# Weight loads tied to matmuls, norm roots on GpSimd, and a new order of norms, V tiles and the last head in a fused decoder layer

**Profiler page.** The page is one execution under the profiler, slowest core; times in us unless marked ns, Lnnn a source line. Parts: engine busy times, 40 slices in busy tenths (PEclk is TensorE's granted clock), DMA queues, the critical chain, the costliest instruction groups (busy, mean ns, idle before and its releaser), DMA issues.

```text
span 2407.7 us, 32141 instructions; the slowest of 8 cores (2389.7 to 2407.7 us)
## 1 busy us (share of the span) xinstructions
PE 2270.4 (94%) x11524; PEld 1051.0 (44%) x11524; DVE 1098.9 (46%) x1876; ACT 609.0 (25%) x1044; POOL 513.8 (21%) x612
## 2 busy tenths in 40 slices
PE   3999999987999999989999999999999979999999
PEld 1444444433444444434444544444444434434444
DVE  1264544455534444454444444666434434454444
ACT  2501111132010111245676665211122211111110
POOL 2300201134201220133544535210011221020100
PEclk8999999999999999999999999999999989999999
DMA  9932713359536651474242535831111442150302
GB/s 184 169 47 36 100 23 53 53 145 205 85 48 87 88 93 48 101 145 59 33 47 37 56 40 78 117 37 26 49 48 49 105 80 27 14 83 10 53 36 105
DMA packets 260586, 174.48 MB, mean 72 GB/s; under 512 B 172112, under 2 KB 239824, under 8 KB 258512
## 3 DMA queue, kind: packets, MB, share of 16 engines
q0 software_dynamic: 152336, 135.82, 34.9%
q1 hardware_dynamic: 108096, 36.62, 8.0%
HBM read 221.56 MB, written 20.97 MB: 101 GB/s over the span
## 4 chain that ended last, share of the span: by engine, by line
PE 84%; DMA 6%; ACT 2%; issue 2%; DVE 2%; POOL 2%; SPq 1%; another core or an unknown queue 0%; DVEq 0%; ACTq 0%; POOLq 0%
PE ps L214 84%; DMA Dw<-ffn_w_gate 2%; DMA C<-C 1%; SPq L214 1%; ACT Dw L214 1%; ACT C L214 1%; DMA A<-xo 1%; POOL C L214 1%; DMA B<-C 1%; DVE A L214 1%; DMA B<-B 1%; DMA B<-Dw 0%; POOL rstd L214 0%; ACT A L214 0%; DMA A<-Dw 0%
## 5 line engine op out<-in xcount | busy, mean ns | idle before, releaser
L214 PE MATMUL ps<-B,Dw 128*128 128x512 bf16 x6144 | 1391.8, 384 | 40.5 <-DVE E L214 20.2
L214 PEld LDWEIGHTS ps<-B,Dw 128*128 128x128 bf16 x6144 | 600.7, 99 | 759.1 <-issue 83.4
L214 DVE TENSOR_TENSOR A<-ps,A 128x512 f32<-128x512 f32 (+2 forms) x768 | 480.5, 644 | 184.1 <-PE ps L214 177.4
L214 ACT ACTIVATE E<-ps 128x512 f32<-128x512 f32 x296 | 176.2, 596 | 1316.6 <-PE ps L214 1276.3
L214 PE MATMUL ps<-Dw,E 128*128 128x512 bf16 x2048 | 467.8, 380 | 29.1 <-DVE A L214 27.1
L214 DVE TENSOR_TENSOR E<-ps,E 128x512 bf16<-128x512 f32 (+1 forms) x288 | 199.0, 691 | 649.1 <-PE ps L214 642.0
L214 PEld LDWEIGHTS ps<-Dw,E 128*128 128x128 bf16 x2048 | 195.4, 98 | 285.0 <-issue 62.4
L214 ACT ACTIVATE Dw<-ps 128x512 bf16<-128x512 f32 (+2 forms) x280 | 163.3, 588 | 259.9 <-PE ps L214 256.7
L214 POOL DMA_DIRECT2D Dw<-ffn_w_gate x70 | 51.6, 737 | 451.6 <-PE ps L214 451.6
L214 POOL TENSOR_TENSOR Dw<-Dw,E 128x512 bf16<-128x512 bf16 x96 | 110.7, 1153 | 142.9 <-ACT Dw L214 142.7
L214 PE MATMUL ps<-B,C 128*128 128x512 bf16 x512 | 121.0, 379 | 0.0
(11 more groups left out here) (88 smaller groups left out, 1086.8 us busy)
## 6 DMA issues: line engine op xcount, KB each, us to landing
Dw<-ffn_w_down POOLq DMA_DIRECT2D x66, 256.0 KB, 10.5
Dw<-w_in POOLq DMA_DIRECT2D x60, 256.0 KB, 5.8
Dw<-ffn_w_gate POOLq DMA_DIRECT2D x56, 256.0 KB, 8.6
Dw<-ffn_w_up POOLq DMA_DIRECT2D x56, 256.0 KB, 10.5
C<-w_ada POOLq DMA_DIRECT2D x24, 512.0 KB, 8.1
A<-xo POOLq DMA_DIRECT2D x4, 2048.0 KB, 11.3
x1s<-A POOLq DMA_DIRECT2D x4, 2048.0 KB, 7.2
A<-x1s POOLq DMA_DIRECT2D x4, 2048.0 KB, 8.7
```

What stands on the lines that cost most here:

```text
L214: ins = getattr(engine, name)(*a, **kw)
```

**Old kernel.**

| what | value |
|---|---|
| median of 3 runs | 2414.03 us (2408.94 to 2418.44) |
| the profiled execution | 2409.29 us |
| its span, slowest core | 2407.7 us (cores: 2389.7 to 2407.7) |
| granted TensorE clock, cores | 0.978 to 0.985 of full speed |
| PE busy | 2270.4 us (94%) |
| PE weight load busy | 1051.0 us (44%) |
| DVE busy | 1098.9 us (46%) |
| ACT busy | 609.0 us (25%) |
| POOL busy | 513.8 us (21%) |
| DMA | 174.48 MB, mean 72 GB/s |

**Reference program.**

```python
def layer(x, c):                       # x (2, 8192, 1024), weights float32
    sh1, sc1, gt1, sh2, sc2, gt2, sh3, sc3, gt3 = split(silu(c) @ w_ada + b_ada, 9)
    h = rms_norm(x, norm_ffn1) * (1 + sc1) + sh1
    x = x + 0.5 * gt1 * ((silu(h @ f1_gate) * (h @ f1_up)) @ f1_down)      # DFF = 2816
    h = rms_norm(x, norm_mix) * (1 + sc2) + sh2
    x = x + gt2 * mixer(h)
    h = rms_norm(x, norm_ffn2) * (1 + sc3) + sh3
    return x + 0.5 * gt3 * ((silu(h @ f2_gate) * (h @ f2_up)) @ f2_down)

def mixer(h):
    q, k, v, u, B, C, g_attn, g_conv = split(h @ w_in)      # q, k, v: 3 groups x 4 heads x 128
    q, k = rms_norm(q, q_norm), rms_norm(k, k_norm)         # per head
    # group g attends causally to keys at distances 0, d, ..., 128 d, with d = 1, 4, 16;
    # the three groups of a head slot are merged with weights ~ their softmax denominators
    y_attn = merged_attention(q, k, v) @ w_attn_branch
    y_conv = (B * conv3(C * u)) @ w_conv_branch             # causal, depthwise
    return (sigmoid(g_attn) * y_attn + sigmoid(g_conv) * y_conv) @ w_out
```

**Change tried.** Every weight load of the FFN beyond a stage's first piece depends on the matmul recorded last before it (`P.last`), and the planned hold after a norm's roots is 14 us, where it was 8. The roots' first step runs on Pool, as the second did. The own tokens' norms in the first FFN start at a planned delay of 20 us, where it was 11, and their modulation 16 us after the scaling, where it was 11. The last norm before the attention is modulated 18 us after its scaling instead of 8, and in three parts. A small activation with the Ln table is put in before the last down projection of the first FFN. In the first head the last V tile is projected and turned ahead of the last q and k tiles; a short V tile no longer flushes the pending q/k sums. The last head but one is no longer finished before the convolution begins, and the last one is finished one channel block later; for that a convolution accumulator, two mask tables and a load of gate weights move.

```diff
@@ -11,6 +11,7 @@
 ALU = mybir.AluOpType
 
 EPS = 1e-6
+HOLD = 14.0
 D = 1024
 KC = 8
 DFF = 2816
@@ -338,7 +339,8 @@
         for _, c in list(rhs.ap)[1:]:
             cols_ *= c
         P.t += max(cols_ / 2400.0, 0.027)
-        return P.op("pe", "matmul", out, lhsT=lhsT, rhs=rhs, start=start, stop=stop)
+        P.last = P.op("pe", "matmul", out, lhsT=lhsT, rhs=rhs, start=start, stop=stop)
+        return P.last
 
     def turn(out, in_, chan):
         return P.op("sp", "dma_start_transpose", out=out, in_=in_, chan=chan)
@@ -363,8 +365,8 @@
     def load_x(src_d, tg):
         P.op("pool", "dma_start", out=xbuf[:, 4 * tg:4 * tg + 4, :], in_=src_d[:, 4 * tg:4 * tg + 4, :], chan=("xg", tg))
 
-    def wide_load(dst, src, chan):
-        return P.op("pool", "dma_start", out=dst, in_=src.rearrange("(k p) n -> p k n", p=128), chan=chan)
+    def wide_load(dst, src, chan, after=()):
+        return P.op("pool", "dma_start", out=dst, in_=src.rearrange("(k p) n -> p k n", p=128), chan=chan, after=after)
 
     slots = [Dw[:, s * 12288:(s + 1) * 12288] for s in range(2)]
 
@@ -374,19 +376,23 @@
                 b[:, 8192:12288].rearrange("p (j n) -> p j n", j=4))
     SV = [slot_views(s) for s in range(2)]
 
-    def load_gu(w, s, j0, nj):
+    def here(paced):
+
+        return (P.last,) if paced else ()
+
+    def load_gu(w, s, j0, nj, paced=True):
 
         n = nj * 128
         for q in range(4):
             for j, nm in ((0, "wg"), (1, "wu")):
                 yield from quiet()
-                wide_load(SV[s][j][:, 2 * q:2 * q + 2, 0:n], w[j][q * 256:(q + 1) * 256, j0 * 128:j0 * 128 + n], (nm, s, q))
+                wide_load(SV[s][j][:, 2 * q:2 * q + 2, 0:n], w[j][q * 256:(q + 1) * 256, j0 * 128:j0 * 128 + n], (nm, s, q), here(paced))
                 yield 3.4
 
-    def load_d(w, s, j0, nj):
+    def load_d(w, s, j0, nj, paced=True):
         for j in range(nj):
             yield from quiet()
-            wide_load(SV[s][2][:, j:j + 1, :], w[2][(j0 + j) * 128:(j0 + j + 1) * 128, :], ("wd", s, j))
+            wide_load(SV[s][2][:, j:j + 1, :], w[2][(j0 + j) * 128:(j0 + j + 1) * 128, :], ("wd", s, j), here(paced))
             yield 3.4
 
     def run(gen):
@@ -483,7 +489,7 @@
 
     def roots(tg, ss):
         c0 = ss * NT + 4 * tg
-        ts(out=rstd[:, c0:c0 + 4], in0=ssb[:, c0:c0 + 4], scalar1=1.0 / D, scalar2=EPS, op0=ALU.mult, op1=ALU.add)
+        ts("pool", out=rstd[:, c0:c0 + 4], in0=ssb[:, c0:c0 + 4], scalar1=1.0 / D, scalar2=EPS, op0=ALU.mult, op1=ALU.add)
         tt("pool", out=rstd[:, c0:c0 + 4], in0=rstd[:, c0:c0 + 4], in1=mhalf[:], op=ALU.pow)
 
     def scaled(tg, xns, ss, i, other):
@@ -519,7 +525,7 @@
             if before is not None:
                 before()
             roots(tg, ss)
-            L.hold = max(L.hold, P.t + 8.0)
+            L.hold = max(L.hold, P.t + HOLD)
             for i in range(4):
                 scaled(tg, xns, ss, i, "dve" if hurry else "pool")
                 for ap, k0, k1 in xns[i].parts:
@@ -531,7 +537,7 @@
         def rest(self, acol, scol, post, dst, hurry):
             for c in range(KC):
                 m = modulated(dst[:, c, :], dst[:, c, :], c, acol, scol, "dve")
-                if c in (2, 5) and not hurry:
+                if c in (2, 5):
                     yield 1.0
             if post is not None:
                 yield 3.0
@@ -603,7 +609,7 @@
             tt(out=wd[:, j, :], in0=wd[:, j, :], in1=gtrows[:, gi, :], op=ALU.mult)
             yield 2.5
 
-    def ffn(passes, pre, post, head=None, flip=0, gates=None, each=None, late=None):
+    def ffn(passes, pre, post, head=None, flip=0, gates=None, each=None, late=None, last=None):
 
         seq = []
         for pi, (w, gi) in enumerate(passes):
@@ -622,11 +628,11 @@
             pi, q, w, gi, j0, nj = seq[p]
             s = (p + flip) % 2
             if what == 0:
-                ups[p] = L.spawn("up", load_gu(w, s, j0, nj))
+                ups[p] = L.spawn("up", load_gu(w, s, j0, nj, p > 0))
                 if p == 0:
                     L.finish(ups[p])
             else:
-                now = load_d(w, s, j0, nj)
+                now = load_d(w, s, j0, nj, p > 0)
                 if p == 0:
                     run(now)
 
@@ -677,6 +683,8 @@
                     L.finish(ups[units[i + 1].p])
                 pre(units[i + 1])
                 gu(units[i + 1], [0])
+            elif last is not None:
+                last()
             if u.tg == 0 and u.p in downs:
                 L.finish(downs[u.p])
             down(u, each if u.p == len(seq) - 1 else None)
@@ -703,7 +711,7 @@
     load_x(xh_d, 3)
     wide_load(blk[2], wada_d[:, 2 * D:3 * D], "blk2")
     P.op("pool", "dma_start", out=brow, in_=bada_d[2 * D:3 * D].rearrange("(o n) -> o n", o=1), chan="brow")
-    run(load_d(f1, 0, *PIECES[0]))
+    run(load_d(f1, 0, *PIECES[0], False))
     n1[0, 0] = None
     n1[0, 1] = L.spawn("n1", norm_pe(1, xn_b, 0, 0, 8), 6.5)
     n1[0, 2] = L.spawn("n1", norm_pe(2, xn_b, 0, 0, 8))
@@ -742,14 +750,14 @@
 
             def mid():
                 load_x(xo_d, tg)
-                n1[1, tg] = Norm("n1", 11.0, tg, xn_b, 2, 0, 8)
+                n1[1, tg] = Norm("n1", 20.0, tg, xn_b, 2, 0, 8, settle=16.0)
 
             def put(m):
                 P.op("pool", "dma_start", out=h2s_d[:, :, tk], in_=hss[tg % 2], chan=("h2s", tg))
             n2[0, tg] = Norm("n2", 1.5, tg, xn_a, 1, 16, 24, mid, put, hss[tg % 2], False, 15.0, before)
         else:
             P.op("pool", "dma_start", out=x1s_d[:, 4 * tg:4 * tg + 4, :], in_=xbuf[:, 4 * tg:4 * tg + 4, :], chan=("x1s", tg))
-            n2[1, tg] = Norm("n2", 0.0 if tg == 3 else 1.5, tg, xn_c[tg % 2], 3, 16, 24, None, None, None, tg == 3, 8.0 if tg == 3 else 11.0)
+            n2[1, tg] = Norm("n2", 0.0 if tg == 3 else 1.5, tg, xn_c[tg % 2], 3, 16, 24, None, None, None, tg == 3, 18.0 if tg == 3 else 11.0)
 
     h2h = C[:].rearrange("p (b k t) -> p b k t", b=4, k=KC)
 
@@ -788,7 +796,10 @@
         if u.pi == 1 and u.tg == 0:
             ring_load()
 
-    ffn([(f1, 0), (f1, 0)], pre, post_all, None, 0, gates)
+    def log_table():
+        act(out=xch[:, 2:3], in_=cols[:, 57:58], func=AF.Ln)
+
+    ffn([(f1, 0), (f1, 0)], pre, post_all, None, 0, gates, last=log_table)
 
     oc = [A[:, 8192 + tb * 6144:8192 + (tb + 1) * 6144] for tb in range(4)]
     oT = [o[:, 0:2048].rearrange("p (h t) -> p h t", h=4) for o in oc]
@@ -804,7 +815,8 @@
     sqb = [Dw[:, 11264 + i * 512:11264 + (i + 1) * 512] for i in range(2)]
     rrb = [Dw[:, 9216 + i * 1024:9216 + (i + 1) * 1024].bitcast(F32) for i in range(2)]
     tt(out=qk[:, 2:3], in0=qk[:, 0:1], in1=qk[:, 1:2], op=ALU.mult)
-    MT = {key: E[:, o:o + 512] for key, o in (((2, 2), 0), ((1, 1), 512), ((1, 0), 1024), ((0, 1), 6176), ((0, 0), 6688))}
+    MT = {key: E[:, o:o + 512] for key, o in (((2, 2), 0), ((1, 1), 6176), ((1, 0), 6688))}
+    MT.update({key: Dw[:, o:o + 512] for key, o in (((0, 1), 23552), ((0, 0), 24064))})
 
     def mask_tables():
 
@@ -867,8 +879,9 @@
                     else:
                         tt(out=dst, in0=shape(pss[pb][:, 0:ncols]), in1=shape(rr[:, 0:ncols]), op=ALU.mult)
                 return put
-        flush()
-        fins[0] = new
+        if kind != "v" or ncols > 128:
+            flush()
+            fins[0] = new
 
     def flush():
         puts = fins[1:]
@@ -981,8 +994,7 @@
                 ring_load()
                 ring_load()
             seq = [own(kind, tb) for tb in (0, 1, 2) for kind in "vqk"] + [halo(kind, x) for x in hg for kind in "vk"]
-            seq += [lambda: v_turn(0, NH[g], Vb), rest] + [own(kind, 3) for kind in "vqk"]
-            seq += [lambda: v_turn(16, 16, Vb)]
+            seq += [lambda: v_turn(0, NH[g], Vb), rest, own("v", 3), lambda: v_turn(16, 16, Vb), own("q", 3), own("k", 3)]
         else:
             seq = []
             for tb in range(4):
@@ -1010,10 +1022,10 @@
 
     wg_all = C[:].rearrange("p (o k n) -> p o k n", o=2, k=KC)
     wide_load(wg_all[:, 0], win_d[:, 7680:8704], "wga")
-    wide_load(wg_all[:, 1], win_d[:, 8704:9728], "wgc")
     xc = E[:, 0:4128].bitcast(F32).rearrange("p (n q) -> p n q", n=16)
     ctmp = [E[:, 4128 + i * 1024:4128 + (i + 1) * 1024].bitcast(F32) for i in range(2)]
-    caccs = [A[:, i * 4096:(i + 1) * 4096].bitcast(F32).rearrange("p (n q) -> p n q", n=16) for i in range(2)]
+    caccs = [ap.bitcast(F32).rearrange("p (n q) -> p n q", n=16)
+             for ap in [C[:, 8192:12288]] + [A[:, (fc % 2) * 4096:(fc % 2 + 1) * 4096] for fc in range(1, KC)]]
     cctr = [0]
 
     def conv_uc(fc, s):
@@ -1041,7 +1053,7 @@
 
     def conv_taps(fc, tb):
 
-        ca = caccs[fc % 2]
+        ca = caccs[fc]
         w0, w1, w2 = cw[:, fc, 0:1], cw[:, fc, 1:2], cw[:, fc, 2:3]
         a, b = ((0, 6), (6, 10), (10, 14), (14, 16))[tb]
         ts(out=ca[:, a:b, :], in0=xc[:, a:b, 1:129], scalar1=w2, scalar2=None, op0=ALU.mult)
@@ -1062,10 +1074,9 @@
             L.tick()
 
```

(5 more changed lines are left out.)

**Effect.** Faster: a run takes 1.3% less time than it did.

| | before | changed |
|---|---|---|
| median | 2411.99 us (2408.94 to 2418.44, 4 runs) | 2380.86 us (2379.68 to 2382.23, 4 runs) |
| span of the profiled execution | 2407.7 us | 2380.2 us |
| spans of the cores | 2389.7 to 2407.7 us | 2356.7 to 2380.2 us |
| granted clock, cores | 0.978 to 0.985 | 0.985 to 0.991 |

The ratio is 0.987, with a 95% interval of 0.985 to 0.9889. The change saves 31 us of about 2412.

What follows compares the result with a forecast made beforehand. The prediction took the tensor engine (PE) to bound the kernel, busy 2270 us of a 2408 us span. Its terms summed as 2414 - 18 - 11 - 7 - 1 + 4 = 2381 us, range 2362 to 2402.

Steps and rivals of the forecast that it cites:

- PE bounds the kernel, so removed waits count nearly in full: Whole kernel: PE is busy 2270 of 2408 us, so every wait of PE removed counts nearly in full.
- Ahead of the second FFN, 11 us back: PE's 16.6 us wait before the second FFN: tying the next piece's twelve weight loads to a matmul returns 11 us.
- 4 us lost at a piece's start: Where a weight piece starts: loads that come later may cost some 4 us.
- Between the two passes of the first FFN, 18 of 27 us of waits: Halo to own pass: later norms and the rstd step on Pool remove about 18 of 27 us of PE waits.
- From the first head to the last, 7 us: Attention heads, PE waits of 11.7 and 10.7 us for DVE: the attention's parts of the change give 7 us.
- 1 us for the clock: Whole kernel: fewer clock drops after gaps add perhaps 1 us of gain.
- The strongest way to a slower kernel: About a dozen norms and piece starts: Pool, standing on matmuls, costs PE 3 us more each; 2425 us; slower 0.04.

**Why the prediction was right, and which of its terms were not.**

The forecast was 2381 us, the measured median 2380.86, down from 2411.99. The main causes of the 31 us, each shown by a run: the parts of the change that lie in the attention take 12 to 13 us off it (alone, 2394.4 us for the whole kernel); tying the second FFN's second weight piece to matmuls takes off 12 us net (alone, 2398.7 us, with -18.5 and +7.0 us in its two stretches); and the own norms' later start, run together with the roots' move to Pool and the longer hold, takes off 8 to 9 us between the two passes of the first FFN. There the delays and the roots' move without the longer hold take off 1.2 us, and the longer hold with all loads tied, without the delays, adds 1.1.

That the total is right to 0.2 us is luck. By stretch the forecast had 18 us between the passes (8.4 measured), 7 net at the second FFN (12), 8 in the attention with its clock term (12.3) and nothing elsewhere (2 lost), and it started from 2414, where the median of the kernel before came to 2412. By kind it had 32 us of waits and 1 us of clock; measured between the same points of the program, medians of eight cores, it was about 22 us of waits and 8 us from faster matmuls.

**PE bounds the kernel, so removed waits count nearly in full.** Right, and too careful: in each of the three stretches the kernel got back more than the wait: 8.4 us for 4.8 us of waits between the passes of the first FFN, 12.3 for 6.2 in the attention, 19.3 for 16.4 ahead of the second FFN. The two stretches that the change leaves alone kept their length: 381.0 us from the convolution to the end of the output projection, before and after, and 379.0 and 378.7 us at the end.

**Ahead of the second FFN, 11 us back, then 4 us lost at a piece's start.** Right in mechanism, both sizes too small. The forecast saw DVE stand behind a norm's last transposes, which shared the DMA with twelve weight loads that Pool had issued early. With nothing but those loads tied, the transposes fell from 18.9 to 5.9 us on one core, PE's 16.6 us wait went, and the stretch became 18.5 us shorter, more than the wait itself. The rest is slower matmuls after the wait. Two windows of 10 us of the kernel before, core 3 (busy time of PE, weight loads, DVE, ACT and Pool; granted clock; DMA):

```profile
1950.00:1960.00 10.00, 0.00 (x0) 0.00 (x0) 0.00 (x0) 0.00 (x0) 0.00 (x0) 0.50 1.10 172
1960.00:1970.00 10.00, 8.12 (x29) 3.32 (x30) 5.81 (x13) 0.60 (x1) 0.00 (x0) 0.70 0.00 1
```

While PE stood idle the granted clock fell to 0.50, which is 1.2 of 2.4 GHz, and in the next window it was 0.70 in the mean; 29 matmuls took 8.12 us there, where the windows at 1.00 hold 48 in 10 us, which makes 2.1 us lost (an estimate from these two rates). The Trainium skill, TensorE: Matmul & The Clock Gate, section "What's actually happening", names the same two levels and says that recent activity of PE decides between them; by that, the trace agrees. The loss was 7.5 us instead of 4: PE waited 4.1 us on the slowest core (4.0 to 6.1 on the eight) for the last gate load of the piece, which was issued less than 1 us before PE came to it, and the granted clock was 0.96 in the 40 us around it. Net, 12 us against the 7 forecast.

**Between the two passes of the first FFN, 18 of 27 us of waits.** Wrong in size, and short of a condition; this is the term that failed. It took the waits for ACT and DVE to go once sums started later and the roots left DVE, and it took nothing to come in their place. PE's idle time there fell by only 4.8 us (24.6 to 19.9 in the median core), and the whole stretch by 8.4. The old waits did shrink, but the norm's transposes now ran later, behind the next load of x and the store of h, and beside weight loads, and PE came to stand on them. With only the delays and the roots changed, one group of four transposes took 39.9 us, PE waited 33.5 us in one piece on that core, and the kernel was no faster (2409.9 us, ratio 1.0012). With the hold at 14 us beside them the stretch became 9.0 us shorter even without any tie, and with ties and the old hold of 8 us it became 2.5 us longer. So the hold, not the tie, is what the delays need there; the forecast gave the hold no term of its own, and I later expected the ties to do its work. How much of this comes through that one group of transposes is not shown: without any tie it took 14.2 to 21.1 us instead of 11.1 to 12.6, and the stretch was as short. Even in the changed kernel a wait of 9 to 15 us remained there on seven of eight cores, on the slowest because the third own norm's transposes still met a load of x, a store of h and four weight loads; on the eighth it didn't come, and that core ended at 2356.7 us, beside 2380.2 for the slowest. Whether the short waits shrank by the delays or by the roots' move is open: no run takes the two apart.

On why the two kinds of transfer slow one another: the Trainium skill, DMA: Bandwidth & Descriptors, section "Queues, rings and completion order", says that a DMA engine takes turns among the queues that have work, packet by packet. The traces agree as far as they go: four transposes took 5.3 to 6.5 us with no load beside them, 12.1 to 13.9 us right behind a load of x and a store of h alone (the first own norm of the changed kernel, eight cores), and 39.9 us with five weight loads besides, where the same group took 12.2 us in the changed kernel, whose weight loads come after it.

**From the first head to the last, 7 us, and 1 us for the clock.** Too small: 12.3 us in the changed kernel, 13.0 with these parts alone. The waits fell by 6 to 7 us (29.0 to 22.8 us of idle time, 22.3 with these parts alone), so that size was right, but not the waits that the forecast named. It took the 7 us out of PE's 22.4 us of waits for DVE; on the core that was slowest before, with these parts alone, these fell by 3.3 us, and the waits for ACT and Pool, which had no term, by 5.2 (6.6 to 1.4). The other 5 us are faster matmuls: the same ones ran in 485.3 us instead of 490.7, and the granted clock around the last head was 1.00 on every core instead of 0.97 to 0.99. The forecast's 1 us for the clock, meant for the whole kernel, is its weakest size: it was 8. In the first head the piece that can be seen is the norm: before, DVE stood 4.79 us on the last norm's transposes, and with the modulation queued later it doesn't. By the points of equal count the gain is about 3.4 us in the first head, then comes in steps of 1 to 2 us in the heads behind it, and 3.3 us where the last head meets the convolution. No run took these parts singly, so the split among them rests on where the steps lie. The Ln table doesn't save a load: there are three loads of 1.28 us before and after, one of them only stands elsewhere.

**The strongest way to a slower kernel: Pool stands on matmuls, and roots and scalings behind it come late.** It did not happen at a size that shows. Pool does stand on PE for 47.65 us before the second FFN's loads, but in the own pass, where every load is tied, the stretch grew by 0.6 us, and without any tie by 2.9.

What stays unexplained is 2.1 us more from the start to the end of the halo pass. The kernel without any tie has it too (+2.4 us), and the one with all loads tied but none of the rest has +0.5 us, so the ties don't make it; the kernel with the attention's parts alone has +1.6 us, so the roots and the delays don't make most of it either. In seven of the eight profiles the cores lie 2 to 6 us apart in this stretch.

**What to carry to other kernels.**

A queue that only issues transfers runs ahead of the bottleneck engine as far as its buffers allow, and its loads then land among transfers that somebody waits for; tying a load to a matmul puts it where the plan meant it. What counts then is the last load of a piece, not the first: here the first was issued 20 us ahead of its use and cost nothing, the last less than 1 us ahead, and PE waited 4 to 6 us for it. Before moving a norm later, look at what its transposes will then share the DMA with: here the move was worth nothing until the loads were held for longer. And size a removed wait with the slow matmuls after it, from a row of the granted clock, not by the wait alone: a quarter of this gain was faster matmuls.

**What the runs showed of the hardware that I had not expected.**

Four DMA transposes of 128x1024 each took from 5.3 us to 45.3 us, over eight times as long, and a load of x with a store of h just ahead of them was enough to more than double their time. And the effect scatters over the cores of one execution: with the hold at 8 us, the same stretch of the same program took 123.2 us on one core and 149.1 on another, while the stretch from the convolution to the end of the output projection took 381.0 us on every core of every kernel.
